# Pooling branch ahead of the convolution branch, with buffers of its own

### What does this kernel compute?

```python
h = rmsnorm(x, g_pre)
proj = h @ w_in
p_in, p_gate, c_val, c_glu, c_gate, q, x_gate = [proj[..., i * W:(i + 1) * W] for i in range(7)]
a = pool_mix(concat([pool_buf, p_in]), ...) * silu(p_gate)      # trailing means over 2/4/8/16 rows, minus the row, then a map per group
u = c_val * sigmoid(c_glu)
cv = silu(layernorm(causal_dwconv(concat([conv_buf, u]), ...))) # depthwise, 31 rows
bconv = cv * silu(c_gate)
cattn = softmax(q @ mk / sqrt(128)) @ mv * silu(x_gate)         # 4 heads, 256 memory rows
br = einsum('bsnw,nwd->bsnd', stack([a, bconv, cattn]), w_branch)
merged = sum(sigmoid(merge_logits) * br, axis=2)
x_new = x + rmsnorm(merged @ w_out, g_post)
```

### Which lines change?

The pooling stage's projections and window sums come directly behind A. The GLU projections of the convolution follow, then the four small matmuls of pooling and their products with the gate, then the convolution. The convolution's gate projections move from ahead of the convolution to behind its statistics. The gate buffer becomes two, the pooling scratch buffers and the state tile leave the shared region, and the weight ring shrinks from 11 slots to 9. The post-norm weights are loaded at the merge's start instead of D's.

```diff
-    gate = v3(carve(1024, BF16), 4)
+    gateA = v3(carve(1024, BF16), 4)
+    gateB = v3(carve(1024, BF16), 4)
...
-    NSLOT = 11
+    NSLOT = 9
     slots = [carve(1024, BF16) for _ in range(NSLOT)]
     gpre = carve(2048)
+    sttile = carve(512)
+    ptmp = [carve(527) for _ in range(2)]
+    mix = [carve(256, BF16) for _ in range(4)]
+    tmpP = carve(16)
...
-    LA = 4
+    LA = 3
...
-    def phase_barrier(pool_too=False):
+    def phase_barrier(pool_too=False, tokens=None):
...
+        if tokens is not None:
+            bt = list(tokens)
...
+            bt_afterA = [(e, S.cnt[e]) for e in ('pe', 'act', 'dve') if S.cnt[e] > 0]
...
-            mark(f"p{p}l{l}:conv")
-            phase_barrier()
             tokmaj = samp or p == 3
...
+            mark(f"p{p}l{l}:pool")
...
+            for jb in range(2):
+                ip, Wp, trp = wget()
...
+                    pool_rd.append(tmx)
+                    pool_pending.append((j, mx, tmx))
...
+            mark(f"p{p}l{l}:conv")
+            phase_barrier(tokens=bt_afterA)
             dbg_stop('SB0', samp, l)
             u_wr = []
...
-            dbg_stop('SC0', samp, l)
-            gate_w = []
-            for jb in range(2):
-                ig, Wg, trg = wget()
...
+            for (j_, mx_, tmx_) in pool_pending:
+                pend[0] = (j_, mx_, tmx_)
+                pool_mm()
+                t_a_last = pool_ep()
...
             t_mean = S.op('act', lambda E, bm=bm, N=N: E.activation(out=mean_sb[:, 0:N], in_=banks[bm][:, 0:N], func=AF.Copy), [tmm] + stat_free)
             bank_free[bm] = t_mean
+            dbg_stop('SC0', samp, l)
+            gate_w = []
+            for jb in range(2):
+                ig, Wg, trg = wget()
...
-            mark(f"p{p}l{l}:pool")
-            phase_barrier()
...
             mark(f"p{p}l{l}:merge")
-            phase_barrier()
+            btm = phase_barrier()
+            t_gp = S.dma('sp', gpost, gpost_d[:, l * 1024:(l + 1) * 1024], "ldg", deps=btm)
...
             bt = phase_barrier()
-            t_gp = S.dma('sp', gpost, gpost_d[:, l * 1024:(l + 1) * 1024], "ldg", deps=bt)
```

More of the change, by code:

```diff
@@ L206, in build_program @@
     tmpB = tcarve(512)
[L207 to L211, removed]
     treset()
@@ L247, in layer_blocks @@
         for jb in range(2):
+            bl.append((win_d[l, B_PGATE + jb], 8, g0))
+        for jb in range(2):
+            bl.append((win_d[l, B_PIN + jb], 8, g0))
+        for jb in range(2):
             bl.append((win_d[l, B_CGLU + jb], 8, g0))
@@ L251, in layer_blocks @@
             bl.append((win_d[l, B_CGATE + jb], 8, g0))
-        for jb in range(2):
-            bl.append((win_d[l, B_PGATE + jb], 8, g0))
-        for jb in range(2):
-            bl.append((win_d[l, B_PIN + jb], 8, g0))
         for jb in range(2):
@@ L424, in dbg_stop @@
                   S.dma('sp', dbg_q, QT.rearrange("p a b -> p (a b)"), "dbg4", bt),
-                  S.dma('sp', dbg_g, gate.rearrange("p a b -> p (a b)"), "dbg5", bt),
+                  S.dma('sp', dbg_g, gateB.rearrange("p a b -> p (a b)"), "dbg5", bt),
                   S.dma('sp', dbg_h, hT.rearrange("p a b -> p (a b)"), "dbg6", bt)]
@@ L524, in build_program @@
                     sample_hist_u = te
+            dbg_stop('SB1', samp, l)
+            mark(f"p{p}l{l}:pool")
+            gate_w = []
+            for jb in range(2):
+                ig, Wg, trg = wget()
+                tm = None
+                for jj in range(2):
+                    j = 2 * jb + jj
+                    b, tm = proj(Wg, jj, [trg])
+                    tg = S.op('act', lambda E, N=N, b=b, j=j: E.activation(out=gateB[:, j, 0:N], in_=banks[b][:, 0:N], func=AF.Silu),
+                              [tm] + gateB_free[j])
+                    bank_free[b] = tg
+                    gate_w.append(tg)
+                wrel(ig, tm)
@@ new lines, in build_program, with pool_mm @@
+            tokb_p = 6 if tokmaj else None
+            tm_tp = None
+            t_a_last = None
+            pool_rd = []
+            pool_pending = []
+            pend = [None]
+            pend2 = [None]
+            def pool_mm():
+                if pend[0] is None:
+                    return
+                j_, mx_, tmx_ = pend[0]
+                pend[0] = None
+                b2 = get_bank()
+                tm2 = mm_group(banks[b2][:, 0:N], [(poolwb[l][:, j_ * 128:(j_ + 1) * 128], mx_[:, 0:N])], [tmx_, t_pw[l]], b2)
+                mix_free4[j_] = tm2
+                pend2[0] = (j_, b2, tm2)
@@ new lines, in pool_ep @@
+            def pool_ep():
+                if pend2[0] is None:
+                    return None
+                j_, b2, tm2 = pend2[0]
+                pend2[0] = None
+                ta = S.op('dve', lambda E, N=N, b2=b2, j=j_, l=l: E.scalar_tensor_tensor(
+                    out=brb[:, j, 0:N], in0=banks[b2][:, 0:N], scalar=par[:, P_PSC + l * 4 + j:P_PSC + l * 4 + j + 1],
+                    in1=gateB[:, j, 0:N], op0=ALU.mult, op1=ALU.mult), [tm2, gate_w[j_]] + br_free)
+                bank_free[b2] = ta
+                gateB_free[j_] = [ta]
+                return ta
@@ new lines, in build_program @@
+            for jb in range(2):
+                ip, Wp, trp = wget()
+                tlast = None
+                for jj in range(2):
+                    j = 2 * jb + jj
+                    win = WINS[j]
+                    b, tm = proj(Wp, jj, [trp])
+                    tlast = tm
+                    if samp:
+                        xe = psext[:, j]
+                        o_ap = xe[:, :, 15:23]
+                        i0 = banks[b][:, 0:N].rearrange("p (b s) -> p b s", s=8)
+                        wdeps = [sample_hist_p]
+                        L = 23
+                        sl_ = lambda ap, a, b_: ap[:, :, a:b_]
+                        tv = [ptmp[q][:, 0:16 * 23].rearrange("p (b s) -> p b s", s=23) for q in range(2)]
+                    else:
+                        xe = pext[l][:, j]
+                        o_ap = xe[:, 15:15 + N]
+                        i0 = banks[b][:, 0:N]
+                        wdeps = carry_tok[('p', l)]
+                        L = 15 + N
+                        sl_ = lambda ap, a, b_: ap[:, a:b_]
+                        tv = [ptmp[q][:, 0:L] for q in range(2)]
+                    tw = S.op('dve', lambda E, o_ap=o_ap, i0=i0: E.tensor_copy(out=o_ap, in_=i0), [tm] + list(wdeps) + pool_rd[-1:])
+                    bank_free[b] = tw
+                    s_ap = xe
+                    v = 0
+                    tprev = tw
+                    d = 1
+                    qi = 0
+                    while d < win:
+                        dst = tv[qi]
+                        tprev = S.op('dve', lambda E, dst=dst, s_ap=s_ap, v=v, d=d, L=L, sl_=sl_: E.tensor_tensor(
+                            out=sl_(dst, v + d, L), in0=sl_(s_ap, v + d, L), in1=sl_(s_ap, v, L - d), op=ALU.add), [tprev, t_a_last])
+                        s_ap = dst
+                        v += d
+                        d *= 2
+                        qi ^= 1
+                    mx = mix[j]
+                    if samp:
+                        mo = mx[:, 0:N].rearrange("p (b s) -> p b s", s=8)
+                    else:
+                        mo = mx[:, 0:N]
+                    tmx = S.op('dve', lambda E, mo=mo, s_ap=s_ap, xe=xe, L=L, sl_=sl_, win=win: E.scalar_tensor_tensor(
+                        out=mo, in0=sl_(s_ap, 15, L), scalar=1.0 / win, in1=sl_(xe, 15, L), op0=ALU.mult, op1=ALU.subtract),
+                        [tprev, mix_free4[j]])
+                    if p == 0:
+                        S.op('dve', lambda E, s_ap=s_ap, j=j: E.tensor_tensor(out=tmpP[:, 0:15], in0=s_ap[:, 15:30],
+                                                                              in1=par[:, P_ICNT + j * 16:P_ICNT + j * 16 + 15], op=ALU.mult), [tmx], sig=True)
+                        tmx = S.op('dve', lambda E, mx=mx, xe=xe: E.tensor_tensor(out=mx[:, 0:15], in0=tmpP[:, 0:15], in1=xe[:, 15:30], op=ALU.subtract),
+                                   [('dve', S.cnt['dve'])])
+                    pool_rd.append(tmx)
+                    pool_pending.append((j, mx, tmx))
+                if tokmaj:
+                    tm_tp = mm_group(banks[tokb_p][:, jb * 256:(jb + 1) * 256],
+                                     [(hT[:, k, tl * 128:(tl + 1) * 128], Wp[:, k, :]) for k in range(8)], [trp] + t_h, tokb_p)
+                    hT_rd.append(tm_tp)
+                    tlast = tm_tp
+                wrel(ip, tlast)
@@ new lines, in build_program @@
+            if tokmaj:
+                tcp = S.op('dve', lambda E: E.tensor_copy(out=tok_c, in_=banks[tokb_p][:, :]), [tm_tp] + tokbuf_free('c'))
+                bank_free[tokb_p] = tcp
+                if samp:
+                    st = S.dma('sp', pools_new_d[l], tok_c, "st_c", [tcp])
+                else:
+                    st = S.dma('sp', poolp_d[l], tok_c[113:128, :], "st_c", [tcp])
```

(93 more changed lines are left out.)

### What did one profiled run look like?

The page is one execution under the profiler, slowest core; times in us unless marked ns, Lnnn a source line. Parts: engine busy times, 40 slices in busy tenths (PEclk is TensorE's granted clock), DMA queues, the critical chain, the costliest instruction groups (busy, mean ns, idle before and its releaser), DMA issues.

```text
span 2614.6 us, 28531 instructions; the slowest of 8 cores (2590.5 to 2614.6 us)
## 1 busy us (share of the span) xinstructions
PE 1733.9 (66%) x9600; PEld 917.9 (35%) x9600; DVE 1105.7 (42%) x2459; ACT 621.9 (24%) x1041; POOL 273.0 (10%) x496
## 2 busy tenths in 40 slices
PE   2287869693969677847878693969687925352435
PEld 1132334242424333423344242424433524342434
DVE  1154454554354554435454454455455425023402
ACT  1122222222222322222222322222322212211221
POOL 1000010010001100100010010001000100320131
PEclk9677789796989798968998897989797956565656
DMA  8631393258226722961393259225722954796478
GB/s 156 129 71 26 55 165 53 44 94 176 49 45 110 121 41 40 166 129 31 49 166 64 44 86 184 50 45 93 126 46 37 153 116 81 109 167 122 75 112 149
DMA packets 90440, 246.76 MB, mean 94 GB/s; under 512 B 9216, under 2 KB 25856, under 8 KB 90106
## 3 DMA queue, kind: packets, MB, share of 16 engines
q0 software_dynamic: 79040, 209.75, 49.8%
q1 hardware_dynamic: 11258, 35.18, 4.3%
HBM read 442.36 MB, written 14.14 MB: 175 GB/s over the span
## 4 chain that ended last, share of the span: by engine, by line
PE 47%; DVE 21%; DMA 19%; ACT 6%; issue 5%; POOL 1%; DVEq 1%; SPq 0%; ACTq 0%; POOLq 0%
PE ps L313 45%; DVE arena L828 4%; DMA arena<-gpost 3%; DMA arena<-ck 3%; DMA arena<-x 3%; DVE arena L729 2%; DMA arena<-w_br 2%; DVE arena L347 2%; DVE arena L990 2%; DMA arena<-w_out 2%; DVE arena L599 2%; DMA y<-arena 1%; DMA arena<-gmem 1%; ACT arena L640 1%; DVE arena L985 1%
## 5 line engine op out<-in xcount | busy, mean ns | idle before, releaser
L313 PE MATMUL ps<-arena 128*128 128x512 bf16 (+4 forms) x8224 | 1628.0, 365 | 366.9 <-DVE arena L740 123.5
L313 PEld LDWEIGHTS ps<-arena 128*128 128x128 bf16 (+1 forms) x8224 | 828.5, 108 | 1165.4 <-issue 616.4
L354 PE MATMUL ps<-arena 128*128 128x128 bf16 x304 | 38.4, 307 | 353.5 <-DVE arena L347 353.2
L69 POOL DMA_DIRECT2D arena<-w_in x260 | 139.0, 547 | 1109.9 <-PE ps L313 1093.4
L928 ACT ACTIVATE arena<-ps 128x512 f32<-128x512 f32 (+1 forms) x240 | 125.8, 533 | 410.9 <-PE ps L313 360.5
L599 DVE TENSOR_SCALAR arena<-arena 128x128 bf16<-128x128 bf16 x1240 | 203.9, 249 | 38.5 <-PE ps L313 38.4
L69 POOL DMA_DIRECT2D arena<-w_br x120 | 64.6, 546 | 1049.6 <-PE ps L313 1007.1
L940 DVE TENSOR_TENSOR arena<-ps,arena 128x512 f32<-128x512 f32 (+1 forms) x80 | 48.9, 612 | 294.8 <-PE ps L313 266.2
L828 DVE RECIPROCAL arena<-ps 128x512 f32<-128x512 f32 x32 | 107.5, 3358 | 152.7 <-PE ps L313 150.2
L354 PEld LDWEIGHTS ps<-arena 128*128 128x128 bf16 x304 | 29.4, 138 | 362.7 <-issue 362.7
L339 DVE TENSOR_REDUCE arena<-arena 128x1 f32<-128x1024 f32 x38 | 45.4, 1217 | 112.4 <-ACT arena L337 111.5
(11 more groups left out here) (81 smaller groups left out, 1054.8 us busy)
## 6 DMA issues: line engine op xcount, KB each, us to landing
arena<-w_in POOLq DMA_DIRECT2D x260, 512.0 KB, 12.1
arena<-w_br POOLq DMA_DIRECT2D x120, 256.0 KB, 5.5
arena<-w_out POOLq DMA_DIRECT2D x40, 512.0 KB, 12.6
arena<-x SPq DMA_DIRECT2D x17, 512.0 KB, 14.8
y<-arena SPq DMA_DIRECT2D x17, 512.0 KB, 10.4
arena<-ck POOLq DMA_DIRECT2D x32, 256.0 KB, 5.3
arena<-cv POOLq DMA_DIRECT2D x32, 256.0 KB, 4.5
arena<-gpost SPq DMA_DIRECT2D x10, 512.0 KB, 11.2
```

The lines of the kernel that those rows point to most:

```text
L69: E.dma_start(out=out, in_=in_).then_inc(sems[key], 16)
L313: t = S.op('pe', lambda E, lt=lt, rh=rh, i=i, n=n: E.matmul(out_ap, lhsT=lt, rhs=rh, start=(i == 0), stop=(i == n - 1)), d, sig=(i == n - 1))
L354: tt = S.op('pe', lambda E, k=k, xb=xb, pb=pb: E.transpose(out=pb[:, k * 128:(k + 1) * 128], in_=xb[:, k * 128:(k + 1) * 128], identity=id ...
```

### What were the times without the change?

| | |
|---|---|
| time, median of 2 | 2714.85 us (2652.12 and 2777.58) |
| profiled execution: time, span of its slowest core | 2616.24 us, 2614.6 us |
| TensorE busy | 1733.9 us (66%) |
| VectorE busy | 1105.7 us (42%) |
| ScalarE busy | 621.9 us (24%) |
| chain that ended last | PE 47%, DVE 21%, DMA 19%, ACT 6% |
| granted TensorE clock, mean of the eight cores | 0.803 to 0.818 |

### Faster or slower?

The kernel now needs 0.68% more time.

The changed kernel takes 2632.2 us (median of 11 runs); the kernel before took 2606.71 us beside it (median of 10 runs). Some executions of either kernel take longer while the cores of one die show a lower granted clock, so the ratio is that of the others: 1.0068, interval 1.0044 to 1.0092, slower by 0.7% or some 18 us. The profiled executions of the two kernels hide the difference: their slowest cores span 2614.6 and 2614.4 us, since the one of before (2616.24 us) lies above the 2601 to 2611 us of most of its kernel's timed runs. In the mean of the eight cores' spans, 2600.6 and 2605.7 us, 5 us of it are left.

A forecast was written before the change was run, and what follows sets the result against it. TensorE sets the pace in a prompt layer and waits for VectorE. Stage about nothing, up to 32.1 us saved, 10 to 20 lost, a few gained: likeliest 2640 us, close to the faster earlier time, range 2565 to 2715.

The forecast's parts named there:

- The reordered stage gives about nothing: Prompt layers' reordered pooling, convolution and attention projections: about 17 us a layer gained, 15 to 18 paid, over eight layers.
- waits for the window sums of pooling: TensorE in the pooling stage: 123.5 us of waits in all would go, about 17 us a layer.
- slow restart: TensorE after each new wait: a restart like an earlier one where 18 matmuls took 6.10 us.
- the first diagonal tile of the convolution: TensorE ahead of the convolution: a new wait of about 8 us while VectorE does pooling and diagonal products.
- the gate's SiLUs now delay the LayerNorm on ScalarE: Attention projections: the LayerNorm's Ln starts some 7 us later, so TensorE waits about 7 us for banks.
- the sample layers' earlier state loads: The two sample layers: a few microseconds gained by loading the state earlier.
- The price of the ring: Merge: nine slots for eleven leave branch weights to be loaded inside their group, costing 10 to 20 us.
- The gain from the post-norm weights: VectorE's waits for the post-norm weights: loading them earlier saves up to 32.1 us.
- The faster end that the forecast named: LayerNorm runs under attention projections without a stop: 12 to 14 us a layer stay, about 2545 us.

### Why was the prediction right and wrong?

The change makes the kernel 0.7% slower because it shrinks the weight ring from 11 slots to 9 to pay for its buffers. The kernel before with 9 slots and nothing else changed took 1.08% longer, 28 us; the changed kernel with 11 slots came out at 0.9915 of the kernel before instead of 1.0068. The reordering, the change's main part, is worth nothing by itself (ratio 0.9993), and the earlier load of the post-norm weights gives 0.6%.

The forecast of 2640 us lay 12 us under the shorter of the two times it knew, 2652.12 us: a little faster. The changed kernel came out some 18 us slower than the kernel before, because one of the forecast's terms was too small and another too large.

**"The reordered stage gives about nothing": right, and by the forecast's mechanism.** The forecast said that TensorE's waits for the window sums of pooling go, about 17 us a layer, and that two new ones pay them back, each with a slow restart: about 8 us for the first diagonal tile of the convolution, which the moved gate projections no longer cover, and about 7 us in the attention projections, because the gate's SiLUs now delay the LayerNorm on ScalarE. The trace of the changed kernel has them at 8.60 and 7.56 us. In the run with the reordering alone they sum to 173.1 us (94.7 + 78.4); gone are 157.2 us for the pooling sums (123.5, and 33.7 in the first pass, where the sums end in another instruction) and the 22.2 us for diagonal tiles that the 94.7 replaces. A third new wait, 12.7 us for a copy of pooling rows in the last prompt pass and the sample pass, was not foreseen. Each new wait was then taken away alone. With the convolution's gate projections back ahead of the convolution, where their 32 matmuls cover the building of the diagonal tile, the first fell to 1.21 us and the kernel took 82 us less than the changed one. With the LayerNorm issued ahead of the gate SiLUs on ScalarE, the second broke up into short waits and the kernel took 53 us less. So the two waits come from the order of work on TensorE and on ScalarE. The few microseconds forecast for the sample layers' earlier state loads did not show: with the reordering alone, the stretch from the transposes to the scores took 195.8 us in the two sample layers, 194.9 before.

The first wait is seen on VectorE, in the changed kernel's timeline of that engine:

```profile
915.14 0.69 DVE L669 TENSOR_TENSOR arena<-ps,arena 128x512 bf16<-128x512 f32 x1 [2.98 <-PE ps L313]
915.75 2.71 DVE L564 SCALAR_TENSOR_TENSOR arena<-ps,arena 128x512 bf16<-128x512 f32 x4
918.57 0.19 DVE L700 COPY arena<-arena 128x60 f32<-128x60 f32 x1
918.68 10.17 DVE L712 TENSOR_SCALAR arena<-arena 128x128 bf16<-128x128 bf16 x62
```

After the GLU's last product come 2.71 us of pooling products and the first half of 10.17 us of diagonals, and TensorE has nothing but pooling's small matmuls to do meanwhile. The second is seen on ScalarE:

```profile
958.95 0.60 ACT L741 ACTIVATE arena<-ps 128x512 f32<-128x512 f32 x1 [3.92 <-PE ps L313]
...
969.30 0.60 ACT L751 ACTIVATE arena<-ps 128x512 bf16<-128x512 f32 x1 [1.13 <-PE ps L313]
969.91 1.28 ACT L759 ACT_TABLE_LOAD   x1
971.21 0.63 ACT L759 ACTIVATE arena<-arena 128x512 f32<-128x512 f32 x1
...
986.38 2.07 ACT L787 ACTIVATE arena<-ps 128x512 bf16<-128x512 f32 x4 [0.94 <-DVE arena L769]
```

The LayerNorm's Ln (L759) waits behind the last gate SiLU (L751), and the attention gates (L787), whose banks TensorE needs back, wait until the LayerNorm has ended. With the gate projections back ahead of the convolution, no gate SiLU stands ahead of the Ln (timeline of ScalarE in that run):

```profile
926.13 0.60 ACT L754 ACTIVATE arena<-ps 128x512 f32<-128x512 f32 x1 [3.92 <-PE ps L313]
930.35 1.28 ACT L759 ACT_TABLE_LOAD   x1 [3.62 <-DVE arena L757]
```

ScalarE begins on it 4.2 us after the start of the copy of the mean (L754), 11.0 us in the changed kernel (L741, then L759). Yet the second wait stays at 7.74 us in that run, since the 32 gate matmuls no longer run beside the LayerNorm either. Of the runs made, it shrinks only in the one with the Ln ahead of the gate SiLUs, where the LayerNorm starts first and these matmuls run beside it.

**The price of the ring: the step that failed.** The forecast put the loss from loading branch weights inside the merge group at 10 to 20 us, without a row or a sum behind the figure. The merge lost 39.2 us in the changed kernel, and 40.3 us with the small ring alone, which made the kernel 28 us longer; in the changed kernel, going from 11 to 9 slots cost about 40 us, the same within the intervals. The mechanism was right, but its price was 28 to 40 us where the forecast had 10 to 20. The timeline of GpSimd, which issues the weights' loads, shows it. A merge group holds six slots and gives them all back at its end; then six loads start. In the kernel before:

```profile
1053.47 0.54 POOL L69 DMA_DIRECT2D arena<-w_br  x1 [12.47 <-PE ps L313]
1053.99 1.60 POOL L69 DMA_DIRECT2D arena<-w_in  x3
1055.56 1.09 POOL L69 DMA_DIRECT2D arena<-w_br  x2
1069.01 0.54 POOL L69 DMA_DIRECT2D arena<-w_br  x1 [12.36 <-PE ps L313]
```

and in the changed kernel:

```profile
1047.51 1.60 POOL L69 DMA_DIRECT2D arena<-w_br  x3 [14.12 <-PE ps L313]
1049.06 1.63 POOL L69 DMA_DIRECT2D arena<-w_in  x3
1064.98 1.60 POOL L69 DMA_DIRECT2D arena<-w_br  x3 [14.29 <-PE ps L313]
```

Before, one block of the group that is starting was still to be loaded; with 9 slots, all three branch blocks are. A branch block lands 5.7 us after its issue by the page's median, about when the three gate projections ahead of it have ended, so each branch product waits some tenths of a microsecond. From one group's loads to the next it is 17.5 us here (1064.98 - 1047.51), 15.5 before (1069.01 - 1053.47). Worked out over all prompt layers and cores, the first of a layer's four groups loses nothing, and the other three lose 1.7, 1.8 and 1.3 us: the 4 to 5 us by which a prompt layer's merge grows, from 63.5 to 67.8 us.

Part of this came back elsewhere. With the small ring alone the gap before the transposes, where the next pass's rows are loaded, got 13.3 us shorter, and those loads landed in 12.9 us in place of 14.8. The Trainium skill, DMA: Bandwidth & Descriptors, section "Issuing engines are not separate DMA queues", says that transfers from all issuing engines run on the same DMA engines and interleave. This case is in line with it: the rows land sooner where fewer slots ask for weights, and the post-norm weights landed in 11.2 us among the weights at D's start, and in 4.3 us from the merge's start. No run isolated the cause of either.

**The gain from the post-norm weights: over-sized.** The forecast let the whole 32.1 us of VectorE's waits for them count, as an upper bound. With that load moved alone the kernel gained 15 us: VectorE waits 16.4 us more in the same place for the norm's factor from ScalarE, which the late weights had covered.

**The sum.** With 0 for the stage, up to 32 gained and 10 to 20 lost, the forecast's terms came to 12 to 22 us faster at most. With the measured sizes, 0, 15 gained and 28 to 40 lost, they come to 13 to 25 us slower, and 18 were measured. The product of the three parts' ratios, each measured alone, is 1.0042, and the whole measured 1.0068 (1.0044 to 1.0092); what is left lies within the intervals of the parts, and no run isolated it. The faster end that the forecast named, a LayerNorm that runs under the attention projections without a stop, did not come about in this order; with the LayerNorm ahead of the gate SiLUs on ScalarE the stretch up to the scores was 57.6 us shorter than in the changed kernel.

### What carries over to other kernels?

Work moved to another place may have been filling a gap where it stood: before moving it, look at what the engines did under its old place and at what stands behind its new one in the queue of the engine that drains it. Buffers aren't free even where they fit: a ring whose consumer takes several slots at once and gives them back together has to hold that many and the next ones, or the loads fall into the group that needs them. Here 11 slots, six and five more, left one block to be loaded late, and 9 left three. A wait for a transfer is an upper bound for what an earlier transfer can give, since another wait may lie under it.

### What did the runs show of the hardware?

A wait was followed by a slow restart, as the forecast had it from the kernel before. The changed kernel's TensorE around its two gaps, in stretches (us, busy time and count, granted clock, DMA share and GB/s):

```profile
915.00:924.00 9.00, 0.48 (x3) 0.73 0.80 155
924.00:928.00 4.00, 3.92 (x10) 0.50 0.02 4
928.00:954.00 26.00, 25.67 (x116) 0.97 0.00 0
```

After 8.60 us without work the first 4 us ran at a granted clock of 0.50, 1.2 GHz, and 10 matmuls took 3.92 us; then the clock was near its full 2.4 GHz. The Trainium skill, TensorE: Matmul & The Clock Gate, section "What's actually happening", describes such a gate, which follows how busy the engine has been; the trace agrees. So a removed wait can give back more than its length: taking 7.4 us out of the first gap, in the run with the gate projections ahead of the convolution, also brought the convolution behind it from 29.59 to 26.98 us, and a prompt layer got 9 to 10 us shorter.
